# Four token blocks' first-level maxima in the query phase, copies and low parts moved between engines, and spreading from expert block 44 in a diffusion layer with 16,384 experts

### What is the reference?

```python
def _peer(h, w_q, keys1, keys2, u, v):
    q = (h @ w_q).reshape(b, n, PEER_HEADS, PEER_D_KEY)      # 8 heads, 2 x 128
    s1 = jnp.einsum('bnhd,kd->bnhk', q[..., :half], keys1)    # 128 sub-keys each
    s2 = jnp.einsum('bnhd,kd->bnhk', q[..., half:], keys2)
    v1, i1 = lax.top_k(s1, PEER_TOPK)                         # first level, 16 each
    v2, i2 = lax.top_k(s2, PEER_TOPK)
    cand = (v1[..., :, None] + v2[..., None, :]).reshape(b, n, PEER_HEADS, 256)
    top_v, top_i = lax.top_k(cand, PEER_TOPK)                 # second level
    e1 = jnp.take_along_axis(i1, top_i // PEER_TOPK, axis=-1)
    e2 = jnp.take_along_axis(i2, top_i % PEER_TOPK, axis=-1)
    ids = e1 * PEER_N_KEYS + e2
    wts = jax.nn.softmax(top_v, axis=-1)
    ...
        ue = jnp.take(u, idx, axis=0)
        act = jnp.einsum('td,tkd->tk', hx, ue)
        coef = w * jax.nn.gelu(act, approximate=False)
        ve = jnp.take(v, idx, axis=0)
        return jnp.einsum('tk,tkd->td', coef, ve)
```

### What was edited?

The searches of all four token blocks take their first-level maxima in the query phase, so each pair of queries has eight lists instead of six. The copies of the key scores out of PSUM go from VectorE to ScalarE, and the low parts of query units 7 to 15 from VectorE to GpSimd. `PART_A` goes from 48 to 44, and with it everything that is counted from it. The rows that VectorE multiplies between the search steps are dealt out anew: 13 in the third search and 13 in the fourth, instead of 14 and 12, still 26 with 10 more behind them.

```diff
-PART_A = 48
+PART_A = 44
...
-IN_QUERIES = 3
-SEARCH_ROWS = ((0,) * 7, (0,) * 7, (2,) * 7, (1,) * 12)
-SEARCH_AT = ((14, 10), (25, 14))
+IN_QUERIES = 4
+POOL_QUERIES = 7
+SEARCH_ROWS = ((0,) * 7, (0,) * 7, (2,) * 6 + (1,), (2,) * 6 + (1,))
+SEARCH_AT = ((14, 12), (26, 12))
...
             apply_gain(3, gg_last)
+            def rest_query(n):
+                pool.wait_ge(split_hi, n + 1)
+                pool.tensor_tensor(ws_lo[slot(n)][:], raw[:, n % RAW, :], ws_hi[slot(n)][:].bitcast(F32),
+                                   ALU.subtract).then_inc(split_lo, 1)
+
+            pool.wait_ge(split_lo, 28 + POOL_QUERIES)
+            for m in range(POOL_QUERIES, 2 * PH):
+                rest_query(28 + m)
             begun = False
             placed = gathers_at()
...
+            def take_s(m):
+                act.wait_ge(s_done, m + 1)
+                dst = s_all[:, :, m * KEYS:(m + 1) * KEYS]
+                act.activation(dst, ps[:, 2 + m % 2, :].rearrange("p (b k) -> p b k", b=TB), ACT.Copy).then_inc(s_taken, 1)
...
                 if m >= 2:
                     take_q(m - 2)
+                if m >= 3:
+                    take_s(m - 3)
...
             take_q(2 * PH - 2)
+            take_s(2 * PH - 3)
             round_u(1, *unit_used(n_units - 3))
             take_q(2 * PH - 1)
+            take_s(2 * PH - 2)
             round_u(2, *unit_used(n_units - 3))
             round_u(3, *unit_used(n_units - 3))
+            take_s(2 * PH - 1)
...
-            def take_s(m):
-                dve.wait_ge(s_done, m + 1)
-                dst = s_all[:, :, m * KEYS:(m + 1) * KEYS]
-                dve.tensor_copy(dst, ps[:, 2 + m % 2, :].rearrange("p (b k) -> p b k", b=TB)).then_inc(s_taken, 1)
...
             def take_pair(m):
-                take_s(m)
                 if m % 2:
...
             for m in range(2 * PH):
+                if 3 <= m < POOL_QUERIES:
+                    rest_unit(28 + m)
                 if m >= 3:
-                    rest_unit(28 + m)
                     take_pair(m - 3)
...
-                search(tb, i % IN_QUERIES, rows_between(SEARCH_ROWS[i]))
+                search(tb, i, rows_between(SEARCH_ROWS[i]))
```

### Where does the old version spend its time?

How to read it: one execution, slowest core, us unless ns; L and a number is a source line. 1 busy time by engine, 2 the same in 40 slices (tenths; PEclk the granted TensorE clock), 3 DMA queues, 4 the chain that set the end, 5 groups by cost and what they waited for, 6 DMA issues and landing times.

```text
span 1467.2 us, 22340 instructions
## 1 busy us (share of the span) xinstructions
PE 1441.1 (98%) x8191; PEld 1270.7 (87%) x8191; DVE 1223.1 (83%) x2510; ACT 579.9 (40%) x877; POOL 643.7 (44%) x461
## 2 busy tenths in 40 slices
PE   9999999999999997999999999999999999999998
PEld 4888877788999997999999999888888888888886
DVE  5787768778999999999999966788787878787876
ACT  4423234622333333444555433343333333333333
POOL 0220100010589996344333332276566656665650
PEclk9999999999999998999999999999999999999999
DMA  9873323134369998799999899999999999999993
GB/s 377 296 259 98 135 98 115 43 101 158 125 223 321 328 316 283 279 373 394 389 378 378 285 345 362 351 385 415 348 370 365 377 367 372 358 379 373 368 352 137
DMA packets 164777, 432.00 MB, mean 294 GB/s; under 512 B 18656, under 2 KB 67552, under 8 KB 164704
## 3 DMA queue, kind: packets, MB, share of 16 engines
q1 hardware_dynamic: 78208, 195.54, 36.6%
q0 software_dynamic: 46656, 169.89, 31.4%
q10 hardware_dynamic: 39840, 65.71, 12.0%
HBM read 385.70 MB, written 45.37 MB: 294 GB/s over the span
## 4 chain that ended last, share of the span: by engine, by line
PE 79%; DVE 16%; DMA 2%; ACT 1%; issue 1%; POOL 0%; SPq 0%; ACTq 0%; DVEq 0%
PE ps L1908 24%; PE ps L1909 24%; PE ps L1910 24%; PE ps L2316 3%; DVE rows L1664 2%; DVE ps L1698 1%; DVE ps L1702 1%; DVE picks L1704 1%; DMA ada_w<-w_ada 1%; PE ps L2254 1%; DMA g_dram<-g_buf 1%; DVE tv L1622 1%; DVE tv L1625 1%; DVE cand L1675 1%; DVE ti L1623 1%
## 5 line engine op out<-in xcount | busy, mean ns | idle before, releaser
L1908 PE MATMUL ps<-hT_hi,ws_hi 128*128 128x352 f32 (+1 forms) x992 | 336.5, 339 | 2.3 <-ACT g_buf L1065 1.1
L1909 PE MATMUL ps<-hT_lo,ws_hi 128*128 128x352 f32 (+1 forms) x992 | 331.1, 334 | 0.0
L1910 PE MATMUL ps<-hT_hi,ws_lo 128*128 128x352 f32 (+1 forms) x992 | 330.8, 334 | 0.0
L1908 PE MATMUL ps<-vs_hi,coef_hi 128*128 128x512 f32 x768 | 299.0, 389 | 1.2 <-DVE coef_lo L1865 1.2
L1909 PE MATMUL ps<-vs_lo,coef_hi 128*128 128x512 f32 x768 | 298.8, 389 | 0.0
L1910 PE MATMUL ps<-vs_hi,coef_lo 128*128 128x512 f32 x768 | 298.8, 389 | 0.0
L1106 ACT ACTIVATE vs_hi<-blk_raw 128x1024 fp32r<-128x1024 f32 x128 | 135.6, 1060 | 244.4 <-PE ps L1910 241.4
L749 POOL DMA_INDIRECT rows<-u_nat,ids x128 | 151.6, 1184 | 181.2 <-DVE sp_act L1664 158.6
L772 POOL TENSOR_TENSOR vs_lo<-blk_raw,vs_hi 128x1024 fp32r<-128x1024 f32 x60 | 144.1, 2401 | 144.4 <-DVE coef_lo L1865 144.4
L1050 ACT ACTIVATE ws_hi<-blk_raw 128x1024 fp32r<-128x1024 f32 x104 | 110.1, 1059 | 219.4 <-PE ps L1910 219.0
L1908 PEld LDWEIGHTS ps<-hT_hi,ws_hi 128*128 128x128 f32 x992 | 186.8, 188 | 9.7 <-issue 4.1
(11 more groups left out here) (344 smaller groups left out, 2355.4 us busy)
## 6 DMA issues: line engine op xcount, KB each, us to landing
blk_raw<-u_t SPq DMA_DIRECT2D x128, 512.0 KB, 5.8
blk_raw<-v_nat SPq DMA_DIRECT2D x128, 512.0 KB, 6.9
g_dram<-g_buf ACTq DMA_DIRECT2D x124, 192.0 KB, 5.3
grp_g<-g_dram ACTq DMA_DIRECT2D x31, 768.0 KB, 7.7
w_dram<-w_stage SPq DMA_DIRECT2D x32, 512.0 KB, 10.9
grp_w<-w_dram ACTq DMA_DIRECT2D x31, 512.0 KB, 13.9
part_w<-w_ada POOLq DMA_DIRECT2D x24, 512.0 KB, 6.3
raw<-w_in SPq DMA_DIRECT2D x20, 512.0 KB, 6.6
```

Source lines behind the costliest of these rows:

```text
L1908: pe.matmul(o, lh, rh, start=start, stop=False, skip_group_check=True)
L1909: pe.matmul(o, lh, rl, start=False, stop=False, skip_group_check=True)
L1910: return pe.matmul(o, ll, rh, start=False, stop=stop, skip_group_check=True)
```

### How fast was the old version?

| What | Value |
|---|---|
| median of three runs | 1468.03 us |
| the profiled execution's own time | 1469.01 us |
| its span in the profile | 1467.2 us |
| TensorE matmul (PE) busy | 1441.1 us, 98% |
| VectorE (DVE) busy | 1223.1 us, 83% |
| GpSimd (POOL) busy | 643.7 us, 44% |
| ScalarE (ACT) busy | 579.9 us, 40% |
| PE busy from 560 to 570, and 570 to 580 us | 4.59 us at clock 0.84, and 7.43 us at clock 0.65 |
| DVE busy from 420 to 560 us | 97% to 99% in each stretch |
| key-score copies on DVE, line 1605 | 0.69 us each |
| query low parts on DVE, line 1231 | 1.22 us median |

### What was expected?

The prediction took TensorE, 98% busy, as the bound; its softmax wait would grow from 8.0 to about 15 us, 7 us lost, perhaps 1 less with quieter DMA, giving 1474 us, between 1467 and 1480; slower by over 0.2% had 0.66.

### What happened to the run time?

The edit hardly moved the run time (+0.45%).

The changed kernel takes 1474.68 us (median; 1473.26 to 1481.79), the kernel before, run beside it, 1468.1 us (1466.07 to 1471.71). The ratio is 1.0045, with a 95% interval from 1.0026 to 1.0065: slower by 6.6 us. The profiled execution took 1475.04 us, its span is 1473.2 us.

A forecast was written before the change was run, and what follows sets the result against it.

The forecast's parts named there:

- TensorE arrives sooner: Before the softmax's transposes: spreading starts four blocks sooner, at 3.87 us each, so TensorE arrives 15.5 us sooner, near 549.
- The gathers don't follow: Gathers before the softmax: last issued near 555, landing near 561, transposes near 564; wait about 15 us instead of 8.0.
- quieter DMA: At the last gathers: DMA may land them sooner, making the 7 us loss perhaps 1 us less.
- What VectorE was spared: VectorE's work up to the softmax: would end some 17 us sooner, near 555.
- the fourth block's first level: VectorE's search of the fourth token block: some 18 us without its rows, moved into the query phase.
- the longer lists: VectorE, last pair of queries: eight lists instead of six, about 3 us more.
- The moved work: Query phase: low parts and copies go where VectorE has idle time and TensorE shows no wait for them.
- the whole growth of the wait: TensorE's wait for the softmax: about 15 us in place of 8.0, so 7 us lost.
- The other side: Last gathers land some 10 us sooner, VectorE ends near 553, about 1464 us; faster by over 0.2% had 0.14.

### Why was the prediction right?

The forecast was 1474 us, slower, and 1474.68 us was measured.

1. **The main cause.** The start of the spreading moved forward by four expert blocks, and the softmax that it needs did not come forward as far, mainly because the last gathered rows reached VectorE too late, and in a smaller part because VectorE's own work would have ended only some 14 us sooner (point 4) where TensorE came 16.5 us sooner. TensorE's wait for it went from 8.0 to 15.9 us, and 6.3 us of this went away when the last gathers alone were issued sooner (point 3). With the start put back to block 48 and everything else of the change kept, the wait was 6.6 us and the kernel took 1466.59 us, 8.1 us less than the changed one; so the start at 44 is the whole of the loss.

2. **TensorE arrives sooner.** Four blocks at 3.87 us were to bring it to the transposes 15.5 us sooner, near 549. It came at 564.00 - 15.9 = 548.1, after 572.57 - 8.0 = 564.6 before: 16.5 us sooner. The 1 us more is not of the change's making as far as the traces show: one group of key scores early in the query phase starts at 304.85 us before and at 303.44 after, 1.4 us sooner. This is scatter from ahead of it: in four variants, which differ from one of these two kernels only in the block at which the spreading starts or in the rows, the same group starts between 302.92 and 306.30.

3. **The gathers don't follow.** The prediction read from the plan that row k is issued behind GpSimd's block 13+k, and that the rows planned behind block 45 come in a row after it. It put the last issue near 555, the landing near 561, the transposes near 564 and the wait near 15 us; the trace has 553.66, 560.98, 564.00 and 15.9. That the landing fits is partly luck: the last gather went out 1.3 us sooner than reckoned, and took 7.32 us to land where the prediction took the 6.42 of the kernel before and hoped for less from quieter DMA (the DMA share stayed at 0.99 from 550 to 560 us). With rows 29 to 35 issued ahead of GpSimd's low parts of blocks 43 to 45, the same work in another order, the wait fell to 9.6 us and the time to 1469.62 us. So 6.3 us of the 15.9 were the order of the gathers. Of the 9.6 us that stayed, 1.6 were still spent waiting for rows, and 8.0 are VectorE's own work.

4. **What VectorE was spared.** Its own work was to end near 555, some 17 us sooner; with rows at hand it would have ended near 555.3. But the 17 is not the sum of its terms: 18 us for the fourth block's first level less 3 for the longer lists make 15. And 555 lies 17 us ahead of the transposes' start at 572.57, which holds 3.2 us of waiting for rows; from VectorE's own end, 572.57 - 3.2 = 569.4, to 555.3 it is 14.1 us. The two slips cancel (569.4 - 15 = 554.4), so that the 555 fits is partly luck. What VectorE was spared was worth little: with the start at 48 VectorE spent 13.5 us waiting for rows (3.2 us in the kernel before), and the moves together brought 1466.59 against 1468.72 us. They pay where VectorE would be later still: with the start at 44 alone and no relief for VectorE, the wait was 25.2 us and the time 1485.43 us, 10.8 us above the whole change.

5. **The moved work.** The copies on ScalarE and the low parts on GpSimd were to cost nothing in the query phase. TensorE's chain has 11 query units from 303.44 to 373.61, 70.2 us, against 69.8 from 304.85 to 374.66 before. The 0.4 us lie in one step, when GpSimd's low parts begin at 320.97; the other units keep their 6.35 us.

6. **The sum.** The prediction set the whole growth of the wait, 7 us, as the loss. The wait grew by 7.9 us; the span grew by 6.0 and the median by 6.6; of the 1.9 us between wait and span, 1.0 is the earlier arrival of point 2, and about as much is one later wait of 1.1 us on ScalarE (`g_buf`, between 840 and 940 us) that only the trace before has. The other side, in which the last gathers would go out some 10 us sooner and the time would come to 1464 us, did not occur, since GpSimd went on block by block, and began the low part of block 45 only at 547.41.

7. **What the prediction left out.** It took the ten rows ahead of the softmax as given. With none of them there the wait at the transposes vanished and the kernel took 1463.79 us, the only one of the variants faster than before by over 0.2%. So these ten rows, gathered and multiplied between the last search and the softmax, hold the softmax back from an earlier start: through their late gathers (the 6.3 us of point 3) and through VectorE's time for them.

### What carries over to other kernels?

When a consumer is moved forward, list every producer that it waits for and look at what paces each of them: here the searches were brought forward by relieving VectorE, but the gathers stayed tied, one per block, to GpSimd's low parts, which follow TensorE. Relief for an engine shows in the time only up to the next thing that it waits for, so read what its new idle time ends on (13.5 us for rows) before counting on it. And work that only happens to stand in front of the critical result, as the ten rows did, is the first to be moved behind it.

### What did the runs show of the hardware?

The wait costs more than its length, as TensorE resumes at about half its clock. These are stretches of the trace after (us, busy time of PE, PEld, DVE, ACT, POOL with their instructions, granted clock, DMA share, GB/s):

```profile
540.00:550.00 10.00, 8.07 (x51) 7.78 (x49) 8.36 (x13) 6.59 (x8) 9.46 (x7) 1.00 0.88 296
550.00:560.00 10.00, 0.00 (x0) 0.00 (x0) 4.25 (x9) 0.00 (x0) 7.56 (x9) 0.55 0.99 385
560.00:570.00 10.00, 6.00 (x29) 6.00 (x30) 9.02 (x15) 0.00 (x0) 1.74 (x2) 0.60 0.68 277
570.00:580.00 10.00, 10.00 (x77) 9.87 (x76) 10.00 (x17) 2.96 (x5) 2.83 (x2) 1.00 0.45 138
```

The clock falls while TensorE stands still and is at 0.60 of full speed in the stretch in which it starts again. In the longer wait of 25.2 us, with spreading from block 44 alone, a whole stretch without a matmul has 0.50, the lower of the clock's two levels:

```profile
560.00:570.00 10.00, 0.00 (x0) 0.00 (x0) 4.42 (x9) 0.00 (x0) 7.56 (x9) 0.50 0.95 347
```

In the changed kernel the transposes behind the wait took 2.18 us, and 0.98 us in the kernel without the ten rows, which had no wait; from the transposes to the first spreading it was 574.77 - 564.00 = 10.8 us against 556.32 - 547.60 = 8.7. So a wait costs some 2 us beyond itself, whether it lasts 8.0 us (583.52 - 572.57 = 11.0 before the change) or 15.9. The Trainium skill, "TensorE: Matmul & The Clock Gate", section "Part 1: The HAM clock gate", has two clocks, 1.2 and 2.4 GHz, with the lower one after idleness; the traces agree, with 2.18 against 0.98 us for the same nine transposes.

What had not been expected is how GpSimd and VectorE hold each other up in the searches. From the timelines of both engines in the trace after:

```profile
522.25 4.42 POOL L735 TENSOR_TENSOR us_lo<-blk_raw,us_hi 128x1024 fp32r<-128x1024 f32 x1 [0.17 <-ACT us_hi L1066]
...
531.34 2.42 POOL L735 TENSOR_TENSOR ws_lo<-blk_raw,ws_hi 128x1024 fp32r<-128x1024 f32 x1
```

```profile
522.10 2.30 DVE L1712 TENSOR_TENSOR ps<-cpf,row_start 128x2048 f32<-128x2048 f32 x1
524.44 2.30 DVE L1716 TENSOR_TENSOR ps<-ps,tif 128x2048 f32<-128x2048 f32 x1
...
531.38 4.55 DVE L1712 TENSOR_TENSOR ps<-cpf,iota_k 128x2048 f32<-128x2048 f32 x1
```

The comparison of line 1712, whose two inputs both lie in SBUF, started first at 522.10, and GpSimd's low part took 4.42 us in place of 2.42; at 531.34 GpSimd started first, and the comparison took 4.55 us in place of 2.30. In both cases whoever came second was later by about the other's length. The multiplication of line 1716, which reads PSUM and one more input, ran its 2.30 us beside the same low part. The Trainium skill, "SBUF — State Buffer", section "Who interferes with whom", says that a VectorE instruction with two SBUF inputs contends with a GpSimd instruction that reads SBUF. Its section "SBUF: two separate sides" says that of two such instructions the one that starts first has the shared ports for its whole length and the other is blocked. The trace agrees with both, at about 2 us each time.
